# Moving VectorE's gathered-row additions from the last group of a stage to its first eight groups

## The edit

It alters only the table of how many rows VectorE adds behind each unit. Group 0 adds 15 rows in place of 9. Groups 1 to 7 add 23 in place of 22, the extra one behind their last unit. Groups 8 to 14 keep 22. The last group keeps its first six units' 13 rows and adds 1 behind the seventh, 14 in place of 27. The sum stays 344, their order is the same, and no other instruction changes.

```diff
 ROWS_UNIT = (2, 2, 2, 2, 2, 3, 2, 2, 3, 2)
-ROWS_UNIT0 = (0, 0, 0, 0, 1, 2, 1, 2, 2, 1)
-ROWS_UNIT_LAST = (2, 2, 2, 2, 2, 3, 5, 3, 4, 2)
+ROWS_UNIT0 = (0, 0, 0, 0, 2, 3, 2, 3, 3, 2)
...
 def rows_added(n):
 
     g, u = divmod(n, UNITS_G)
+    late = sum(ROWS_UNIT) - sum(ROWS_UNIT0)
     if g == 0:
         return sum(ROWS_UNIT0[:u])
-    per_unit = ROWS_UNIT if g + 1 < NG else ROWS_UNIT_LAST
-    return sum(ROWS_UNIT0) + sum(ROWS_UNIT) * (min(g, NG) - 1) + (
-        sum(per_unit[:u]) if g < NG else sum(ROWS_UNIT_LAST) - sum(ROWS_UNIT))
+    done = sum(ROWS_UNIT0) + sum(ROWS_UNIT) * (g - 1) + sum(ROWS_UNIT[:u])
+    return min(done + min(g - 1, late), LATE_ROWS)
```

## The computation

```python
def chunk(ht):                                   # 128 tokens
    ...                                          # top 16 of 16384 experts for each of 8 heads
    ue = u[expert]
    ve = v[expert]
    act = gelu(einsum('thkd,td->thk', ue, ht))
    return einsum('thk,thkd->td', (gate * act).astype(ht.dtype), ve)
...
x = x + peer_ffn(rms_norm(x, g_ffn[layer]), ...)
return rms_norm(x, g_final)
```

## Where the time went without the edit

| | |
|---|---|
| median of three runs | 2674.97 us (2673.85 to 2677.09) |
| the profiled execution's time | 2673.85 us |
| its span in the profile | 2672.1 us |
| busy over the span | PE 97%, DVE 80%, POOL 56%, ACT 33% |
| 2000 to 2060 us, a stretch of the last stage, of 60 us | PE 60.00, DVE 55.73, POOL 43.38, ACT 15.53; 386 GB/s of DMA |
| 2600 to 2672 us, the end, of 72 us | PE 59.65, DVE 59.13; 222 GB/s |
| one row addition (L1603), mean of 344 | 1277 ns, some 1.2 us from start to start |
| TensorE's waits for `add_turn`, 1700 us to the end | 6.3 us in three: 3.3, 1.9 and 1.0 |

### One profiled run, no edit

One profiled execution on the slowest core, in us unless ns is written; L12 is line 12 of the kernel. 1 busy time (PEld: TensorE's weight loads), 2 busy tenths in 40 slices (PEclk: granted clock), 3 DMA queues, 4 the chain that ended last, 5 costly groups with the idle time before them and its releaser, 6 DMA issues.

```text
span 2672.1 us, 41571 instructions
## 1 busy us (share of the span) xinstructions
PE 2589.0 (97%) x15177; PEld 2324.3 (87%) x15177; DVE 2137.8 (80%) x4585; ACT 883.2 (33%) x1656; POOL 1497.7 (56%) x960
## 2 busy tenths in 40 slices
PE   7999989999999999999999999999999999999998
PEld 6777767999999999999999999987888788888886
DVE  6122273589888899999999996769898899989998
ACT  4223252222222222236666664222222222222222
POOL 1111020245666677776655656846776677767763
PEclk9999999999999999999999999999999999999999
DMA  4110023335777899999999999999999999999995
GB/s 149 48 32 25 24 62 121 111 107 166 266 271 268 295 318 325 319 328 365 385 373 380 383 372 375 406 359 366 388 383 387 370 385 385 387 386 376 385 375 220
DMA packets 296526, 763.33 MB, mean 286 GB/s; under 512 B 25808, under 2 KB 116304, under 8 KB 293584
## 3 DMA queue, kind: packets, MB, share of 16 engines
q0 software_dynamic: 110592, 402.70, 40.2%
q1 hardware_dynamic: 161280, 288.88, 31.3%
q10 hardware_dynamic: 24528, 70.26, 6.8%
HBM read 669.47 MB, written 92.27 MB: 285 GB/s over the span
## 4 chain that ended last, share of the span: by engine, by line
PE 61%; DVE 12%; DMA 7%; issue 4%; POOL 2%; ACT 1%; SPq 0%; DVEq 0%; ACTq 0%
PE bank L1659 27%; PE bank L2048 12%; PE wide L2048 9%; PE bank L2019 5%; DMA g_raw<-g_d 4%; PE bank L1879 3%; PE bank L1934 2%; DVE u_row L1393 2%; DMA u_row<-in_v,ids 1%; DVE v_lo L1610 1%; DVE yg L1603 1%; DVE eq L1463 1%; PE bank L1943 1%; DVE a_lo L1567 1%; POOL w_lo L686 1%
## 5 line engine op out<-in xcount | busy, mean ns | idle before, releaser
L745 POOL DMA_INDIRECT d_row<-in_v,ids x344 | 599.4, 1742 | 272.4 <-DVE yg L1603 190.4
L1659 PE MATMUL bank<-h_hi,w_hi 128*128 128x320 f32 (+1 forms) x2368 | 562.0, 318 | 13.4 <-POOL w_lo L686 11.2
L1659 PE MATMUL bank<-h_hi,w_lo 128*128 128x320 f32 (+1 forms) x2368 | 545.2, 312 | 1.0 <-issue 1.0
L1659 PE MATMUL bank<-h_lo,w_hi 128*128 128x320 f32 (+1 forms) x2368 | 544.5, 311 | 0.0
L686 POOL TENSOR_TENSOR w_lo<-w_raw,w_hi 128x1024 fp32r<-128x1024 f32 x144 | 356.7, 2477 | 286.1 <-ACT w_hi L968 209.1
L1393 DVE CUSTOM_DVE_ANT_0 u_row<-wide,u_row 128x1024 f32<-128x1024 f32 x384 | 449.5, 1220 | 22.7 <-DMA u_row<-in_u_rows,ids 10.9
L697 POOL DMA_INDIRECT u_row<-in_u_rows,ids x384 | 385.5, 1004 | 109.9 <-issue 79.3
L1603 DVE SCALAR_TENSOR_TENSOR yg<-d_row,uh,yg 128x1024 f32<-128x1024 f32 x344 | 426.3, 1277 | 1.0
L1659 PEld LDWEIGHTS bank<-h_hi,w_hi 128*128 128x128 f32 x2368 | 392.1, 189 | 19.6 <-ACT act_st L962 8.9
L1659 PEld LDWEIGHTS bank<-h_lo,w_hi 128*128 128x128 f32 x2368 | 398.3, 188 | 2.5
L1659 PEld LDWEIGHTS bank<-h_hi,w_lo 128*128 128x128 f32 x2368 | 397.1, 188 | 3.6 <-issue 1.1
(11 more groups left out here) (225 smaller groups left out, 4297.0 us busy)
## 6 DMA issues: line engine op xcount, KB each, us to landing
w_raw<-in_u SPq DMA_DIRECT2D x128, 512.0 KB
v_raw<-in_v ACTq DMA_DIRECT2D x126, 512.0 KB
act_d<-act_st SPq DMA_DIRECT2D x128, 320.0 KB
g_d<-g_st SPq DMA_DIRECT2D x20, 2048.0 KB
a_raw<-act_d SPq DMA_DIRECT2D x154, 256.0 KB
g_raw<-g_d SPq DMA_DIRECT2D x120, 256.0 KB
w_raw<-in_w_q SPq DMA_DIRECT2D x32, 512.0 KB
w_raw<-in_w_in SPq DMA_DIRECT2D x20, 512.0 KB
```

Source lines behind the costliest of these rows:

```text
L745: nc.gpsimd.indirect_dma_start(d_row[k % DR][:, :], None, v_rows, bass.IndirectOffsetOnAxis(ids[:, c:c + 1], 0)).then_inc(d_in[k % DR], 16)
L1659: ins = pe.matmul(banks[h][:, 0:n], lhs[:, part], rhs[:, k, h * n:(h + 1) * n], start=(k == 0 and lhs is lhs_hi and rhs is h_hi), stop=(k ...
```

## Forecast, written ahead of the run

The prediction took TensorE to bound the last stage, with VectorE a close second feeding it. Its terms, 6 + 1 + 1 - 4.2 = about +4 us, gave 2679 us, 2673 to 2687 in 8 cases of 10.

## On the chip

The kernel now needs 0.68% more time.

The changed kernel takes 2694.07 us (median of 6 runs, 2686.57 to 2694.76) beside 2676.03 us for the kernel before (6 runs, 2671.74 to 2680.17): ratio 1.0068, 95% interval [1.0054, 1.0083], about 18 us slower. (The ratio is not formed from the two medians, so a difference by the ratio and one by the medians can lie some us apart.) The profiled execution took 2693.98 us, its span is 2692.2 us; the two profiled executions differ by 20.1 us. The changed file is one line shorter, so L1587 of before is L1586 here, L1603 is L1602, and so on.

The account below looks back on a forecast made before the run.

Parts of the forecast that it names:

- The six rows in front: Group 0, before TensorE starts group 1: one row fits VectorE's idle time, five delay the start by 6 us.
- The clock's term: Behind TensorE's gap at the start of group 1: a longer gap may cost 1 us more through the sagging clock.
- The middle: Groups 1 to 7: VectorE's idle time absorbs most of each extra row; TensorE's waits of 1.0 and 1.9 us grow 1 us.
- The end: Last group: VectorE, freed of 16 us of rows, adds the turned tile in time, a gain of 4.2 us.
- The strongest way to the other side: VectorE's slack swallows the middle's two short waits and group 1 is delayed only 3 us, giving 2671 us.

## Looking back

### Why the prediction was wrong

The prediction was 2679 us, 2673 to 2687, for a measured 2694.07. Its direction was right; its sum was +4 and the measured difference +18 us.

**The cause of the 18 us.** The moved rows are transfers, and the DMA queues had no room for them where they were put. In the kernel before, the stretch from 1850 to 2600 us already has a DMA share (mean busy share of the 16 DMA engines) of 1.05 at 383 GB/s, while in the last group, where the rows came from, it is 0.59 at 222 GB/s (2600 to 2672 us). With 13 more gathers of 0.5 MB ahead of group 8, a load of `g_raw` (a factor of VectorE's products) took up to 28.1 us to land, with a median of 14.2, VectorE waited up to 9.5 us for one, and TensorE, which has no slack in this stage, waited 18.3 us for VectorE behind the start of group 1 in place of 2.9. The proof is in the two kernels that load only half of each block of V, which takes 2 MB (8 x 0.25) out of each group, of some 21 MB (383 GB/s over the 54.9 us of a group): between them the change costs 5.6 us and not 18, and TensorE waits nowhere behind the start of group 1. With all gathers kept but the moved additions made one column wide, the kernel was still 23 us slower than before; with all additions kept and the 13 gathers left out, 6 us.

**The six rows in front: 6 us of VectorE, and 1 us of clock.** Right in both times. From VectorE's first product to the start of group 1 it took 65.36 us before and 71.34 after, +6.0: five rows behind VectorE's last idle time, at 1.2 us each. The clock's term falls behind that start: the first 18 matmuls there take 7.09 us from start to start in place of 5.83, 1.3 us more. But VectorE's additions are not all that holds this stretch up. With these additions one column wide and all rows gathered it still took 70.0 us, as VectorE then waited 4.2 us for gathered rows; with the additions kept and the gathers left out it took 72.4. Either is enough by itself.

**The middle: VectorE's idle time takes up the extra row, TensorE's two short waits grow by 1 us.** This is the step that failed. From the start of group 1 to the last matmul the time grew by 21.7 us: 15.3 us of waits (18.3 less 2.9) and 6.4 us that are left, most of them for slower matmuls behind the waits (granted clock 0.50 behind the one of 4.76 us), the clock's 1.3 us included. The step looked at VectorE's 1.24 us a row and at the idle time that ScalarE leaves it, and never priced the row's 0.5 MB. At the 383 GB/s of that stretch one row takes 1.4 us of all queues, so six in one group are 8 us of transfers; VectorE's wait for `g_raw` at the start of group 1 grew from 2.71 to 9.50 us, by 6.8. The signs stood in the profile before: a DMA share of 1.05 from 1850 to 2600 us, 39.6 us of VectorE's waits for `g_raw`, more than the 24.1 us in which it waited for ScalarE, and single issues on SP of up to 12.2 us. Where the queues have room, the step holds: with half of each block of V loaded, the change lengthens this stretch by 1.1 us, from 817.9 to 819.0.

**The end: 4.2 us gained.** Right to the tenth. From TensorE's last matmul to the end of the span it was 12.5 us and is 8.3; VectorE adds the turned tile as soon as it is there.

**The strongest way to the other side,** VectorE's slack swallowing the short waits of the middle, did not come about: the delay at group 1 came out at 6.0 us and not 3, and the waits grew. With half of each block of V loaded TensorE's waits behind group 1 were gone in the kernel before as well, so it was transfers that made them, not VectorE's work.

The Trainium skill, page "DMA: Bandwidth & Descriptors", section "Rules for kernel authors", says that DMAs issued from different engines all run on the same 16 DMA engines and interleave. This case agrees: with more gathers issued by GpSimd, the load of `g_raw` that SP issued in 0.43 us ahead of group 1 landed 28.1 us later, where the same load had landed within 19.8 us before. In the Trainium skill the same page, section "Specifications", gives the fabric's ceiling as 435 GB/s and HBM's limit for one core as about 358 GB/s, half of a stack's 716. Here one core moved 383 GB/s over 750 us, above that half, and the changed kernel 378 in the same stretch, so the measured figure is the one to plan with.

**What stays open.** TensorE also waits 5.17 us at group 9 and 2.00 us at group 13, where both kernels add 22 rows; whether a backlog from the groups before reaches so far or the order of transfers shifted by chance, no run tells apart. The kernel before, too, waits for `g_raw` at places that no extra row explains, such as 5.5 us at 2509. The two halves of the change alone cost 10 us (group 0) and 6 us (groups 1 to 7), each with the whole gain at the end (8.3 us from TensorE's last matmul to the end in both); with that gain counted once they come to 20 us beside 18, which their intervals of some 3.5 us either way allow. And that transfers alone cost as much as transfers with additions, and not less, is explained only for group 0, by VectorE's waits of 4.2 us for gathered rows there.

### What to carry to other kernels

Moving work to another time moves its transfers as well: price a moved row by its bytes at the throughput of the stretch that it goes to, not only by the engine that adds it up. A high DMA share alone does not tell whether there is room: here it was 1.05 with waits and still 0.99 without them. What told it were an engine's frequent waits for one small load, 39.6 us in twelve, while TensorE behind it showed only 2.9 us of gaps. A cheap test of such a reading is to make some other transfer lighter and see whether the waits go.

### What the runs showed of the hardware beyond what was expected

A backed-up queue shows at the issuer, not only at the landing: SP's issue of one 256 KB load of `g_raw` took 0.43 us at the median with half of each block of V loaded, and up to 8.16 us in the changed kernel (12.2 us in the kernel before). SP's issues follow each other in order, so what stood behind a long one came late as well. But a short issue is no sign of a short way: the load that landed after 28.1 us was handed over in 0.43. With half of each block of V loaded, the longest issue of `g_raw` was 1.43 us, and even the kernel before became 8.6 us faster by its ratio of 0.9968 (7.4 by the medians), with the work of every engine as it was.
